# A raw buffer of its own for the odd gate chunks of the third mixer, fetched one chunk ahead

## The diff under test

The odd gate chunks of the third mixer (n = 1 and 3) get a third raw buffer, w_raw2, in space that was partly that of wt_raw, the columns of the branch gates. The fetch of chunk 1 waits for the last product of the second mixer and for the sums of the tokens; chunk n + 1 is fetched once the factors of chunk n - 1 are made and chunk n has landed. VectorE makes the sums of chunks 1 and 2 between the combinations of the round before instead of behind them. The fetch of wt_raw moves from ahead of round 0 to round 4, and its split from round 4 to round 6.

```diff
--- before.py
+++ after.py
@@ -203,6 +203,8 @@
         sm_off = over.off
         smH = over("smH", [P, WT * CW], F32R)
         smL = over("smL", [P, WT * CW], F32R)
+        over.off = acc_off - CHUNK * 4
+        raw.append(over("w_raw2", [P, CHUNK]))
         over = Region(rest, eraA_off)
         st_u = over("st_u", [2 + NS, WID])
         over = Region(eraA_off - size([P, WT, 2]) - size([P, 11, WT]) - size([P, 2, WT, P]), eraA_off)
@@ -516,7 +518,7 @@
 
         def raw_of(n):
 
-            return 0 if n < N_Q else n % 2
+            return 2 * (n % 2) if n < N_Q else n % 2
 
         def chunk_of(n):
 
@@ -600,7 +602,9 @@
                 if n == N_Q + 1:
                     sp.wait_ge(*sm_lo(4))
                 else:
-                    factors_made(n - 1 if n == N_Q else n - 2)
+                    factors_made(n - 2)
+                if n == N_Q:
+                    sp.wait_ge(raw_landed[0], 32 * (chunk_of(n - 1) // 2) + 32)
                 load(chunk_of(n), raw_of(n), w_in_k[:, :, col:col + CW], fresh=True)
 
             for q in range(QT):
@@ -649,16 +653,27 @@
                         load(c - 2 + 2 * i, 0, w_in_k[:, :, bass.ds(COL_GM + gate * D_MODEL - CW + i * CW, CW)])
                         load(c - 1 + 2 * i, 1, wk[:, :, bass.ds(i * CW - CW, CW)], WT)
                     continue
-                for i in range(4):
-                    if i:
+                def gate_weights(n):
+                    if n:
+                        sp.wait_ge(raw_landed[0], 32 * (chunk_of(n - 1) // 2) + 32)
+                    for k in (slice(0, KT // 2), slice(KT // 2, KT)):
+                        sp.dma_start(raw[raw_of(n)][:, :].rearrange("p (k n) -> p k n", k=KT)[:, k, :],
+                                     w_in_k[:, k, COL_GM + gate_col + n * CW:COL_GM + gate_col + (n + 1) * CW])\
+                            .then_inc(raw_landed[0], 16)
+
+                gate_col = gate * D_MODEL
+                sp.wait_ge(lo_done, 2 * C_MIX2 - 2)
+                gate_weights(0)
+                sp.wait_ge(lo_done, 2 * C_MIX2)
+                load(c + 1, 1, wk[:, :, 0:CW], WT, fresh=True)
+                sp.wait_ge(*t_lo(4))
+                sp.wait_ge(pe_done, 2 * C_MIX2)
+                gate_weights(1)
+                for i in range(1, 4):
+                    if i < 3:
                         factors_made(i - 1)
-                    else:
-                        sp.wait_ge(lo_done, 2 * C_MIX2 - 2)
-                    load(c + 2 * i, 0, w_in_k[:, :, COL_GM + gate * D_MODEL + i * CW:][:, :, 0:CW], fresh=True)
-                    if i:
-                        sp.wait_ge(*sm_lo(i))
-                    else:
-                        sp.wait_ge(lo_done, 2 * C_MIX2)
+                        gate_weights(i + 1)
+                    sp.wait_ge(*sm_lo(i))
                     load(c + 2 * i + 1, 1, wk[:, :, i * CW:(i + 1) * CW], WT, fresh=True)
             sp.wait_ge(tails_evac, 3)
             out(lruh_p[0], st_h[0:1, :])
@@ -1113,7 +1128,7 @@
 
             def factor_hi(n, q):
                 if q in (0, 2, 5):
-                    act.wait_ge(raw_landed[raw_of(n)], 32 * (chunk_of(n) // 2) + 32)
+                    act.wait_ge(raw_landed[raw_of(n) % 2], 32 * (chunk_of(n) // 2) + 32)
                 else:
                     act.wait_ge(*fac_sum(4 * n + {4: 1, 1: 2, 3: 3, 6: 4}[q]))
                 if n:
@@ -1139,22 +1154,24 @@
 
             for q in (0, 2, 1, 4, 3, 5):
                 factor_hi(0, q)
-                if q == 3:
-                    act.dma_start(wt_raw[:, :, :], w_in[0, :, COL_G:COL_G + P].rearrange("(k p) n -> p k n", p=P))\
-                        .then_inc(gcols_landed, 16)
             for n in range(SEVENS):
                 x = banks(n)
-                if 1 < n <= N_Q:
+                if 0 < n <= N_Q:
                     factor_hi(n, NQ - 1)
                 act.wait_ge(*prod_done(NQ * n + 1))
                 if n:
                     act.wait_ge(*post_done(5 * (n - 1) + 2))
                 nc.scalar.activation(p_first[:, :], x[0], ACT.Copy).then_inc(p_copied.sem, 1)
-                if n < 2 or n > N_Q:
+                if n == 0 or n > N_Q:
                     factor_hi(n, NQ - 1)
                 if 0 < n < N_Q:
                     small_hi(n)
                 if n == N_Q:
+                    act.wait_ge(*fac_lo_p(4 * N_Q))
+                    act.wait_ge(*fac_lo_v(3 * N_Q))
+                    act.dma_start(wt_raw[:, :, :], w_in[0, :, COL_G:COL_G + P].rearrange("(k p) n -> p k n", p=P))\
+                        .then_inc(gcols_landed, 16)
+                if n == N_Q + 2:
                     act.wait_ge(gcols_landed, 16)
                     act.wait_ge(*sm_done(2 * N_Q))
                     nc.scalar.activation(wtH[:, :, :], wt_raw[:, :, :], ACT.Copy).then_inc(wt_hi, 1)
@@ -1711,7 +1728,7 @@
 
                 b = raw_of(n)
                 if k == 0:
-                    dve.wait_ge(raw_landed[b], 32 * (chunk_of(n) // 2) + 32)
+                    dve.wait_ge(raw_landed[b % 2], 32 * (chunk_of(n) // 2) + 32)
                     if n:
                         dve.wait_ge(*fac_lo_v(3 * n - 1))
                     ins = nc.vector.tensor_tensor(sum_a[:, :, :], quad(b, 1, 0), quad(b, 1, 1), ALU.add)
@@ -1768,15 +1785,13 @@
                 if n:
                     dve.wait_ge(*post_done(5 * n))
                 nc.vector.tensor_tensor(u_neg[:, :], p_first[:, :], x[1], ALU.subtract).then_inc(post_done.sem, 1)
-                if n == N_Q:
+                if n == N_Q + 2:
                     dve.wait_ge(wt_hi, 1)
                     nc.vector.tensor_tensor(wtL[:, :, :], wt_raw[:, :, :], wtH[:, :, :].bitcast(F32), ALU.subtract)\
                         .then_inc(wt_lo, 1)
-                if n == 1:
-                    factor_sum(n, 3)
-                if n == 1 or n > N_Q:
+                if n > N_Q:
                     factor_lo(n, 4)
-                if n < 2 or n > N_Q:
+                if n == 0 or n > N_Q:
                     factor_lo(n, 6)
                 if n == SEVENS - 1:
                     block_sum(3)
@@ -1785,7 +1800,7 @@
                         rows = slice(j * DH, (j + 1) * DH)
                         o = 2 * NBLK + j * NBLK
                         nc.vector.tensor_copy(kc_pad[rows, :, o:o + NBLK], kc_sum[rows, 0:2, :]).then_inc(cmp_sums, 1)
-                if more and n > 1:
+                if more and n:
                     factor_sum(n + 1, 0)
                     factor_sum(n + 1, 1)
                 dve.wait_ge(*prod_done(NQ * n + 4))
@@ -1795,7 +1810,10 @@
                 if N_Q + 2 <= n < N_KV_:
                     dve.wait_ge(q_moved, 4 * (n - N_Q - 1))
                 nc.vector.tensor_tensor(assembled(n, 1, 1), x[2], u_pos[:, :], ALU.add).then_inc(post_done.sem, 1)
-                if more and n > 1:
+                if n == 0:
+                    factor_sum(1, 0)
+                    factor_sum(1, 1)
+                if more:
                     factor_sum(n + 1, 2)
                     factor_lo(n + 1, 1)
                     if n >= N_Q:
@@ -1804,15 +1822,10 @@
                 nc.vector.tensor_tensor(assembled(n, 1, 0), x[3], u_pos[:, :], ALU.add).then_inc(post_done.sem, 1)
                 dve.wait_ge(*prod_done(NQ * n + 7))
                 nc.vector.tensor_tensor(assembled(n, 0, 1), u_neg[:, :], x[2], ALU.subtract).then_inc(post_done.sem, 1)
-                if n < 2:
-                    for k in range(3):
-                        factor_sum(n + 1, k)
-                    factor_lo(n + 1, 1)
-                if 0 < n < N_Q:
+                if n < N_Q:
                     factor_sum(n + 1, 3)
                     factor_lo(n + 1, 4)
                     factor_lo(n + 1, 6)
-                if n < N_Q:
                     for m in range(2):
                         small_tile(n, m)
                 if N_KV_ + 2 <= n < SEVENS - 1:
```

## What the kernel has to compute

```python
def _layer_mixers(h, pos, lp, nsa_fn, sc_prev, lru_conv_prev, lru_h0):
    (q, kv_c, kv_s, kv_w, g_nsa, b_sc, c_sc, x_sc, x_lru, y_lru, g_mix) = jnp.split(
        h @ lp['w_in'], SPLIT_POINTS, axis=-1)
    ...
    u_nsa = o_nsa @ lp['w_nsa_out']
    ...
    u_sc = (b_sc * conv_u) @ lp['w_sc_out']
    ...
    u_lru = (hs * jax.nn.gelu(y_lru)) @ lp['w_lru_out']
    gm = jax.nn.sigmoid(g_mix.reshape(B, T, 3, D_MODEL))
    out = (gm[:, :, 0] * u_nsa + gm[:, :, 1] * u_sc + gm[:, :, 2] * u_lru) @ lp['w_o']
    ...

def reference(...):
    ...
    for l in range(DEPTH):
        ...
        xp = xp + mp
        xp = xp + _swiglu(_rmsnorm(xp, norm2_g[l]), w_ffn_in[l], w_ffn_out[l])
        ...
        xs = xs + ms
        xs = xs + _swiglu(_rmsnorm(xs, norm2_g[l]), w_ffn_in[l], w_ffn_out[l])
    y_prompt = _rmsnorm(xp, final_g)
    ...
```

## Where the time went without the edit

| | |
|---|---|
| median of 3 runs | 1139.22 us |
| profiled execution, its time | 1139.27 us |
| profiled execution, its span | 1137.6 us |
| TensorE busy | 1104.1 us, 97% of the span |
| VectorE busy | 557.7 us, 49% |
| ScalarE busy | 413.0 us, 36% |
| GpSimd busy | 476.4 us, 42% |
| granted TensorE clock, mean | 0.994 |

### Profiler output for the unedited kernel

How to read it: one execution, slowest core, us unless ns; L and a number is a source line. 1 busy time by engine, 2 the same in 40 slices (tenths; PEclk the granted TensorE clock), 3 DMA queues, 4 the chain that set the end, 5 groups by cost and what they waited for, 6 DMA issues and landing times.

```text
span 1137.6 us, 20609 instructions
## 1 busy us (share of the span) xinstructions
PE 1104.1 (97%) x8360; PEld 1018.1 (90%) x8360; DVE 557.7 (49%) x785; ACT 413.0 (36%) x609; POOL 476.4 (42%) x289
## 2 busy tenths in 40 slices
PE   6999999998999999899999999999999999999997
PEld 5998999988999988765545699999999999999997
DVE  6867645777757732558753643443322233201142
ACT  5214243343555444344545323343322223222221
POOL 5351544454446534128511244434353434344540
PEclk9999999998999999999999999999999999999999
DMA  7426222424333424451326762232323232323211
GB/s 230 163 74 218 72 82 76 120 66 123 113 120 112 112 80 155 159 147 39 67 58 213 253 235 92 86 100 74 111 74 111 74 111 74 101 75 103 86 63 76
DMA packets 109573, 127.87 MB, mean 112 GB/s; under 512 B 10542, under 2 KB 102854, under 8 KB 107967
## 3 DMA queue, kind: packets, MB, share of 16 engines
q1 hardware_dynamic: 105608, 120.19, 33.9%
q10 hardware_dynamic: 3895, 6.70, 1.9%
HBM read 111.90 MB, written 16.17 MB: 113 GB/s over the span
## 4 chain that ended last, share of the span: by engine, by line
PE 87%; DVE 6%; DMA 2%; issue 2%; ACT 1%; SPq 0%; DVEq 0%; ACTq 0%
PE D L2241 55%; PE E L2241 6%; PE D L2558 4%; PE E L2404 2%; PE E L2405 2%; PE E L2406 2%; PE D L2405 1%; PE D L2406 1%; PE D L2404 1%; DMA w_raw<-in_w_in 1%; PE D L2543 1%; PE D L2544 1%; PE E L2520 1%; DVE nmax L1911 1%; DVE t_sum L1674 1%
## 5 line engine op out<-in xcount | busy, mean ns | idle before, releaser
L873 POOL TENSOR_TENSOR w_lo<-w_raw,w_hi 128x1024 fp32r<-128x1024 f32 (+1 forms) x128 | 312.0, 2460 | 431.5 <-ACT w_hi L996 410.9
L996 ACT ACTIVATE w_hi<-w_raw 128x1024 fp32r<-128x1024 f32 (+1 forms) x128 | 124.8, 1024 | 175.5 <-PE D L2241 125.2
L2241 PE MATMUL D<-onH,w_lo 128*128 128x260 f32 x800 | 161.2, 283 | 0.0
L2241 PE MATMUL D<-onH,w_hi 128*128 128x260 f32 x800 | 161.1, 282 | 0.0
L2241 PE MATMUL D<-onL,w_hi 128*128 128x260 f32 x800 | 161.0, 283 | 0.0
L2241 PE MATMUL D<-hH,w_hi 128*128 128x260 f32 x704 | 148.4, 292 | 0.0
L2241 PE MATMUL D<-hH,w_lo 128*128 128x260 f32 x704 | 142.1, 284 | 0.0
L2241 PE MATMUL D<-hL,w_hi 128*128 128x260 f32 x704 | 142.0, 283 | 0.0
L2241 PEld LDWEIGHTS D<-onH,w_hi 128*128 128x128 f32 x800 | 123.4, 188 | 0.1
L2241 PEld LDWEIGHTS D<-onH,w_lo 128*128 128x128 f32 x800 | 123.3, 188 | 0.0
L2241 PEld LDWEIGHTS D<-onL,w_hi 128*128 128x128 f32 x800 | 123.0, 188 | 0.0
(11 more groups left out here) (455 smaller groups left out, 2260.0 us busy)
## 6 DMA issues: line engine op xcount, KB each, us to landing
w_raw<-in_w_in SPq DMA_DIRECT2D x64, 512.0 KB, 4.9
w_raw<-in_w_ffn_in SPq DMA_DIRECT2D x44, 512.0 KB, 4.2
slot<-in_cache_kv SPq DMA_DIRECT2D x64, 128.0 KB, 2.4
w_raw<-in_w_ffn_out SPq DMA_DIRECT2D x16, 512.0 KB, 4.3
rows_b<-rnorm_d SPq DMA_DIRECT2D x8, 512.0 KB, 4.7
w_raw<-in_w_nsa_out SPq DMA_DIRECT2D x8, 512.0 KB, 6.8
win<-in_cache_win SPq DMA_DIRECT2D x4, 1024.0 KB, 9.3
w_raw<-in_w_o SPq DMA_DIRECT2D x8, 512.0 KB, 3.9
```

Of the source, the lines that this page charges most:

```text
L873: nc.gpsimd.tensor_tensor(wl[b][:, x], raw[b][:, x], wh[b][:, x].bitcast(F32), ALU.subtract)\
L996: nc.scalar.activation(wh[b][:, x], raw[b][:, x], ACT.Copy).then_inc(hi_done, 1)
L2241: ins = mm(out2[:, a, 0:HALF], lhsT, rhs[:, a * HALF:(a + 1) * HALF], start=first, stop=last)
```

## Timing with the edit

Faster: a run takes 0.71% less time than it did.

The changed kernel takes 1130.51 us (median of 4 runs, 1129.38 to 1131.65) against 1138.64 us before (1137.1 to 1139.8): ratio 0.9929, 95% interval 0.9912 to 0.9947, or 8.1 us less. In a second measurement, five runs each in turn with another kernel, it took 1129.97 us against 1139.40 us, ratio 0.9915 (0.9900 to 0.9929).

A forecast was written before the change was run, and what follows sets the result against it. TensorE was taken to bound the kernel almost everywhere; 6.79 us idle plus 3.2 us clock gave 10.0 us, less 0.3 us held back, so 1139.2 - 9.7 = 1129.5 us, range 1127.0 to 1134.0 us.

The forecast's parts named there:

- What bounds the stage and what can go: Third mixer: TensorE bounds the kernel but idles 6.79 us and loses 3.2 us to lowered clock; 10.0 us can go.
- The clock term: Third mixer, clock lowered by TensorE's long pause: about 0.8 us, 2.1 us and 0.3 us, together 3.2 us to win.
- The fetch as the cause: Shared raw buffer: 5.34 us fetch starts at 241.64, sums wait until 247.00, u_neg comes at 259.91; early fetch hides it.
- The order of the sums: VectorE: sums moved between the combinations spread the work from 247.00 to 259.91 over a round; no size of its own.
- What stays: TensorE's small first wait for u_neg, before 222 us, comes from work ahead of the first round and stays.
- The 0.3 us held back: Allowance of 0.3 us kept back from the gain for VectorE's crowded first round in the third mixer.
- All behind it moves up rigidly: Everything behind the third mixer's stage is TensorE-bound and moves up rigidly, so 1139.2 - 9.7 = 1129.5 us.
- The other side: Sums between combinations hold VectorE; TensorE pauses every round, clock falls in several; near 1142 us; chance of slower 0.02.

## Looking back

### Why the prediction was right, and where it was off

The main cause of the 8.1 us (9.7 us by the ratio of the second measurement) is the earlier fetch of the gate chunks. With the third buffer and the early fetches alone, and VectorE's order as before, the kernel took 0.9926 and 0.9941 of the time before in two measurements, 8.4 and 6.7 us less. With the new order alone, and the fetches as before, it took 0.9980, 2.3 us less. The later fetch of wt_raw was part of both kernels, so it can't be what sets them apart.

**What bounds the stage and what can go.** The prediction read 6.79 us of idle TensorE and 3.2 us of lowered clock in the third mixer. That held nearly: from the u_neg of round 0 to that of round 4 the stage went from 73.45 us to 63.61 us, 9.84 us, and the clock stayed at 1.00 throughout. TensorE's idle time in it fell from 7.35 us to 0.90 us, 6.45 us. The clock term was 0.3 us too large: that part was priced from the stretch 250 to 260 with a mean clock of 0.97, but the clock fell there only in the last microsecond (0.65), and TensorE was idle in it (0.00 us busy). About 2.8 us of clock were there to win. Idle time and clock together make 9.3 us of the 9.84 us; the last 0.5 us were not traced.

**The fetch as the cause.** The prediction had the 5.34 us fetch, issued only when the last factor of the chunk before was made, hold up the sums. Right in substance: with the fetches early the stage shrank to 66.65 and 65.08 us in two executions, by 6.8 and 8.4 us, and with the new order but late fetches VectorE stood 5.07 us in front of chunk 1 and TensorE still paused for 4.1 us. The idle time printed ahead of the sums would not have told this size. Before, VectorE was idle for the transfer only 2.09 us and 1.28 us in the two rounds, 3.4 us in all. The late chunk cost more than that in two ways that the prediction didn't name. GpSimd's split of the chunk started with its landing too and ran beside VectorE's second and third sum, which took about 1.8 us each instead of 0.69 us in both rounds. And what round 0 lost was handed on: with the fetch early TensorE's first pause (1.89 us) went, the last combination ahead of the next sums came 2.69 us earlier, and these sums 4.05 us earlier. The longest wait of TensorE fell from 4.6 us to 2.0 us.

**The order of the sums.** The prediction let the moved sums spread the work over a round and gave them no term of their own. With the fetch early they do add something: the whole change took 1129.97 us and the fetches alone 1133.02 us, side by side, with no overlap of the runs. Of these 3.05 us the stage holds 1.43 us in the two traces (63.65 us against 65.08 us), the wait of 2.0 us that the new order removes less the 0.3 us that it adds in round 1. About as much, 1.41 us, stands behind the stage, where one execution had a clock of 0.91 over 20 us and the other 1.00, and isn't shown to come from the order. Putting the sums of round 1 alone behind its combinations brought a wait of 2.0 us back (stage 65.09 us), and putting those of round 0 behind brought one a round earlier (65.28 us). Their times, 0.9933 (0.9917 to 0.9950) and 0.9948 (0.9929 to 0.9968) of the time before, overlap with the 0.9929 (0.9912 to 0.9947) of the whole change, so here it is the traces that show the loss.

**What stays.** The first wait for u_neg was to stay, and it did (0.8 us). The 0.3 us held back for a crowded first round of VectorE came as 0.3 us, but in round 1 and not in round 0, and nothing was worked out for it, so its size is luck: two sums took 2.56 us and 1.66 us in front of the combination that frees a bank.

**All behind it moves up rigidly.** This step failed in the first profiled execution: of 9.84 us won in the stage 7.7 us reached the end. The stage started 0.63 us later, and about 1.3 us were lost where the attention starts, as a copy of keys took 8.14 us and not 6.78 us and TensorE waited 3.0 us for it and not 1.7 us. In the second measurement the copy took 6.80 us, the wait was 1.7 us, and the kernel took 1129.97 us, 0.5 us from the forecast. The start of the stage differs by as much between two executions of the kernel with the fetches alone (220.21 and 221.16), so it isn't shown to come from the change. The 8.1 us of the first measurement (6.0 to 10.0 us by its interval) and the 9.7 us of the second (8.1 to 11.4 us) don't contradict each other, and one profiled execution can't say that the copy made the difference between them. What lengthened the copy in it was not tried.

**The other side.** Sums between the combinations were to hold VectorE and stop TensorE in every round. With the fetch early this didn't happen; it is what the order without the fetch does in rounds 0 and 1, and even so it ended 2.3 us ahead of the kernel before.

### What to carry to other kernels

When a chain shows an engine waiting briefly for a fetch and then working a long row, the short wait is not the whole price of the late fetch: look at what else starts on the same arrival and slows the row (here two sums of 1.8 us instead of 0.69 us), and at what the delay hands on to the next round. Move the fetch first, since an order that puts the consumer between other duties makes it stand in front of a late transfer with those duties behind it. A difference of 3 us in 1130 us needs the two kernels side by side; each against the kernel before, in separate measurements, showed them equal.

### What the runs showed that was not expected

The same 2.0 us pause of TensorE, in two executions of the same kernel (the fetches early, the order as before), was followed by a clock of 0.83 over 10 us in one and of 1.00 in the other; the stage took 66.65 us and 65.08 us. So the fall behind a pause of this length belongs to the execution and not to the kernel, and costs about 1.6 us. Where the clock fell it reached 0.50, the lower of its two levels (1.2 GHz): from 256 to 258 behind the 2.0 us pause, from 260 to 266 behind the 4.6 us pause of the kernel before, from 242 to 248 behind the 4.1 us pause with the new order and late fetches. The last two were seen in the one execution of each kernel that was profiled.

VectorE's sums of 128x512 took 0.68 to 0.71 us with no GpSimd split beside them and up to 2.56 us with one, while combinations of the same round, with one operand in PSUM, kept to 0.41 to 0.43 us. The split beside the 2.56 us sum, GpSimd in the kernel after:

```profile
236.08 2.82 POOL L904 TENSOR_TENSOR smL<-w_raw,smH 128x1024 fp32r<-128x1024 f32 x1 [3.27 <-ACT smH L1153]
```

It ends at 238.90 and the sum at 239.45, 0.55 us later, close to a whole undisturbed sum. The Trainium skill, SBUF — State Buffer, section "Who interferes with whom", says that a VectorE instruction with two inputs in SBUF contends with a GpSimd instruction that reads SBUF, and one with at most one such input, outside VectorE's two-port modes, does not. The trace agrees in both halves: 2.56 us against 0.69 us for the sums, 0.41 to 0.43 us for the combinations, also for the u_neg at 236.55, which ran beside the same split.
